# Two query units moved ahead of the value units, and the value tiles put on seven banks of PSUM

## The chip, the cores and the metric

One core of a Trainium2 chip runs the whole program. The metric is the device time of one launch in microseconds. The engines that matter are TensorE (PE in the profile; PEld is its loading of weights), VectorE (DVE), ScalarE (ACT), GpSimd (POOL), and SyncE (SP), which here only starts DMAs. Each engine works through its own list of instructions in order and waits at semaphores. PSUM, where TensorE puts its results, has eight banks of 512 float32 columns, `psum[:, 0]` to `psum[:, 7]`.

## The reference, cut to what matters

A two-layer trunk: an mLSTM layer with its SwiGLU, shared keys and values made from the residual stream, then a layer of differential attention with its SwiGLU. 512 prompt rows and 64 sample rows go through together (576 columns). The change touches the place where keys, values and the first queries are made:

```python
def _shared_kv(x, kv_g, w_k, w_v, k_g):
    h = _rms(x, kv_g)
    k = _rms((h @ w_k).reshape(B, T, A_HEADS, 2, A_DH), k_g)
    v = (h @ w_v).reshape(B, T, A_HEADS, 2 * A_DH)

def _diff_attention(xm, k_all, v_all, ...):
    q = _rms((xm @ w_q).reshape(B, T, A_HEADS, 2, A_DH), q_g) * (A_DH ** -0.5)
    ...
        s = jnp.einsum('bqhcd,bkhcd->bhcqk', qblk, k_all).astype(jnp.float32)
        p = jax.nn.softmax(jnp.where(mask, s + bias, NEG_BIG), axis=-1)
        a = p[:, :, 0] - lam * p[:, :, 1]
        return jnp.einsum('bhqk,bkhe->bqhe', a, v_all)
```

## The kernel before

**Units.** The weights come as a stream of units of 512 KB. A unit is loaded by SP into one of two `raw` buffers (L412, after the unit before it has been split), split by POOL into a high and a low part (`split_unit`, L594 and L596, after the unit two before it has been used), and multiplied by PE in three products (high by high, high by low, low by high). Units are numbered, and the parity of a number picks the buffer, the pair of banks and the semaphore `evac[0]` or `evac[1]` that counts units read out of PSUM. From `U_AK` = 93 on the order is: eight key units (93 to 100), eight value units (101 to 108), query units 0 to 7 (109 to 116), output units.

**Keys and queries.** `project` (L696) makes one unit for all 576 columns in two banks, 48 matmuls. VectorE scales it into `kf` (`kq_raw`, L2095), ScalarE squares (`kq_square`), PE sums the squares per head (`head_sums`, L1037, banks 6 and 7), VectorE reads the sums (`kq_mean`, L2102), ScalarE guesses the root (`kq_guess`) and VectorE refines and applies it (`kq_finish`, L1748 to L1752 and L2111) into `kt_sb` or `q_sb`. The sums of a unit stand after the product of the next one.

**Values.** `project_values` (L742) turns the product round: activations are loaded as weights and 512 columns of `w_v` move. For each half `nh` (four heads, four units) five row tiles `tt` collect in banks 0 to 4, 120 matmuls a half. At the end of a half ScalarE reads tiles 0, 1 and 4 (L1563) and VectorE tiles 2 and 3 (L2152) into `v_sb`. The second half uses the same five banks, so its first matmul waits for readers of the first half, and query unit 0 after it waits for banks 2 and 3.

**Attention.** After that 43 steps run, five to a head (four tiles of 128 prompt queries, one of the sample). In step g PE makes the scores of tile g (`att_scores`, L1056 to L1063), part of a later query unit (`query_part`, L1107, bank 7, its halves read by `query_first` L2164 and `query_second` L2170), turns the weights of tile g-2 (`att_turn`, L1143) and multiplies the values of tile g-3 (`att_values`, L1160). VectorE does `att_score(g)` (L2126 or L2131, then L2135) and `att_weight(g-1)` (L2192 to L2198), ScalarE `att_exp(g)`. For head h, in steps of head h-1, the query of head h is normed: `query_sums` (L1120, L1126), `query_z` and `query_guess` on ScalarE, `query_newton` (L2175, L2177) and `query_finish` (L2181, L2183) on VectorE. In head 0 this is the query of head 1, query unit 1; `query_part(2, ...)`, all 48 matmuls of query unit 2, stands in steps 0 to 2 of head 0, so steps 3 and 4 have no part of a query unit.

**Buffers.** `q_sb`, the score tiles and the tables of odd heads lie where the activations for keys and values lay (`act[1]`), so they are free only after the last value unit.

**DMAs of this stretch.** SP loads units up to query unit 2, waits for all keys and stores them (`out_k`, eight DMAs), loads query unit 3, then the tables of head 1 (`load_head(1)`: bias, cached keys and values), then stores the values (`out_vp`, `out_vs`), then loads query unit 4.

## Time and profile before

| | us |
|---|---|
| median of 3 runs (1552.51 to 1554.35) | 1552.8 |
| the profiled execution's own time | 1550.98 |
| span of that execution, first to last instruction | 1549.2 |
| PE busy in the span | 1494.4 |
| DVE busy / ACT busy / POOL busy | 855.8 / 418.2 / 750.7 |

A stretch is read by the chain of waits (what ended last, followed back), by the table of waits of one engine, and by the order in time of one engine's instructions. An instruction's line is that of `kernel.py`; where a helper makes it, all its uses share one line. Granted clock is the share of full speed that TensorE had.

### The profile page before, as it was taken

Reading aid. Unit: us, or ns where it says so; the run is one execution under the profiler, and the core shown is the slowest. Engines: PE = TensorE matmul, PEld = TensorE weight load, DVE = VectorE, ACT = ScalarE, POOL = GpSimd, SP = SyncE. Lnnn points to the kernel's source line nnn. Section 1 sums busy time; section 2 is a strip of 40 time slices with the busy share of each in tenths; the row PEclk is TensorE's granted clock in tenths of the full one; section 3 lists DMA queues with packets and bytes.
Section 4 is the critical chain, followed back from the end, with each engine's and each line's share of the span. In section 5 each row is a group of like instructions: output and inputs, shape, how many; then the busy total and the mean of one; then the engine's idle time right before and its main releaser. Section 6 shows DMA issues by size and latency. Waiting matters only on the chain.

```text
span 1549.2 us, 31662 instructions
## 1 busy us (share of the span) xinstructions
PE 1494.4 (96%) x12494; PEld 1410.9 (91%) x12494; DVE 855.8 (55%) x1517; ACT 418.2 (27%) x894; POOL 750.7 (48%) x456
## 2 busy tenths in 40 slices
PE   5999999999999999999999989998999999999998
PEld 4998898999999999999998777776999999999998
DVE  6503455544442144345574066787777579557587
ACT  4302444211110001112311046675321123111132
POOL 2445322545555545454544432433655565555554
PEclk8999999999999999999999989999999999999999
DMA  9455423443446333544222242122222223222222
GB/s 365 132 177 166 137 69 110 138 149 122 182 153 230 96 134 126 185 151 141 86 83 70 76 178 84 52 74 70 67 70 81 81 78 113 69 82 81 86 94 99
DMA packets 56954, 183.52 MB, mean 118 GB/s; under 512 B 6376, under 2 KB 8816, under 8 KB 56864
## 3 DMA queue, kind: packets, MB, share of 16 engines
q1 hardware_dynamic: 54528, 179.34, 34.5%
q10 hardware_dynamic: 2336, 2.92, 0.5%
q8 instruction: 63, 1.03, 0.3%
q14 instruction: 27, 0.22, 0.0%
HBM read 171.69 MB, written 10.55 MB: 118 GB/s over the span
## 4 chain that ended last, share of the span: by engine, by line
PE 88%; DVE 7%; issue 2%; ACT 2%; ACTq 0%; DMA 0%; SPq 0%; DVEq 0%
PE psum L696 58%; PE psum L742 7%; PE psum L938 7%; PE psum L707 3%; PE psum L1107 2%; PE psum L1197 2%; PE psum L944 1%; PE psum L1160 1%; PE psum L1056 1%; DVE sc L2126 1%; DVE tmp L1775 1%; PE psum L1147 1%; PE psum L1037 1%; PE psum L845 1%; DVE act_lo L1786 1%
## 5 line engine op out<-in xcount | busy, mean ns | idle before, releaser
L594 POOL TENSOR_SCALAR w_hi<-raw 128x1024 fp32r<-128x1024 f32 (+1 forms) x168 | 190.8, 1136 | 601.5 <-PE psum L696 481.6
L596 POOL TENSOR_TENSOR w_lo<-raw,w_hi 128x1024 fp32r<-128x1024 f32 (+1 forms) x168 | 434.4, 2586 | 14.0
L696 PE MATMUL psum<-act_hi,w_hi 128*128 128x288 f32 (+1 forms) x1952 | 426.8, 300 | 4.8 <-DVE act_lo L1786 1.9
L696 PE MATMUL psum<-act_lo,w_hi 128*128 128x288 f32 (+1 forms) x1952 | 420.2, 296 | 0.0
L696 PE MATMUL psum<-act_hi,w_lo 128*128 128x288 f32 (+1 forms) x1952 | 420.2, 297 | 0.0
L696 PEld LDWEIGHTS psum<-act_hi,w_hi 128*128 128x128 f32 x1952 | 315.8, 190 | 11.5 <-issue 5.8
L696 PEld LDWEIGHTS psum<-act_hi,w_lo 128*128 128x128 f32 x1952 | 315.9, 189 | 0.0
L696 PEld LDWEIGHTS psum<-act_lo,w_hi 128*128 128x128 f32 x1952 | 315.4, 189 | 0.0
L696 PE MATMUL psum<-hid_both,w_hi 128*128 128x288 f32 x704 | 122.6, 296 | 0.0
L696 PEld LDWEIGHTS psum<-hid_both,w_hi 128*128 128x128 f32 x704 | 103.6, 189 | 0.6 <-issue 0.6
L696 PE MATMUL psum<-hid_both,w_lo 128*128 128x288 f32 x352 | 75.4, 296 | 0.0
L1802 DVE SCALAR_TENSOR_TENSOR x<-psum,mod,x 128x288 f32 (+2 forms) x72 | 25.6, 411 | 89.9 <-PE psum L696 89.4
L938 PE MATMUL psum<-hid_both,w_ring 128*128 128x288 f32 x440 | 73.8, 295 | 0.0
L1829 DVE SCALAR_TENSOR_TENSOR tmp<-tmp,tiny 128x512 f32<-128x512 f32 (+1 forms) x44 | 71.6, 1666 | 2.5
L1824 DVE COPY tiny<-psum 128x2 f32<-128x2 f32 x22 | 3.5, 159 | 118.1 <-PE psum L696 118.1
L938 PE MATMUL psum<-mix_hi,w_ring 128*128 128x288 f32 x320 | 66.6, 295 | 2.0 <-DVE w_ring L2289 2.0
L2311 DVE SCALAR_TENSOR_TENSOR tmp<-tmp,tiny 128x512 f32<-128x512 f32 (+1 forms) x44 | 65.3, 1524 | 3.1 <-ACT tmp L1491 1.0
L742 PE MATMUL psum<-w_hi,act_hi 128*128 128x512 f32 x160 | 63.7, 398 | 3.1 <-DVE kf L2095 1.6
L1467 ACT ACTIVATE hid_both<-tmp 128x576 f32 (+1 forms) x22 | 15.1, 686 | 191.1 <-DVE tmp L1829 191.1
L938 PEld LDWEIGHTS psum<-hid_both,w_ring 128*128 128x128 f32 x440 | 63.6, 188 | 0.1
L742 PE MATMUL psum<-w_lo,act_hi 128*128 128x512 f32 x160 | 63.1, 395 | 0.0
L742 PE MATMUL psum<-w_hi,act_lo 128*128 128x512 f32 x160 | 63.1, 394 | 0.0
(336 smaller groups left out, 2343.6 us busy)
## 6 DMA issues: line engine op xcount, KB each, us to landing
raw<-in_w_stream SPq DMA_DIRECT2D x153, 512.0 KB, 3.6
ada_quad<-in_ada_w SPq DMA_DIRECT2D x48, 512.0 KB, 5.6
raw<-in_w_down SPq DMA_DIRECT2D x32, 704.0 KB, 4.4
ada_ring<-in_ada_w SPq DMA_DIRECT2D x32, 512.0 KB, 4.3
ada_first<-in_ada_w SPq DMA_DIRECT2D x8, 1024.0 KB, 16.4
line_rep<-line SPq DMA_DIRECT2D x8, 352.0 KB, 4.6
line<-line_rep SPq DMA_DIRECT2D x8, 352.0 KB, 5.1
x<-in_x SPq DMA_DIRECT2D x4, 576.0 KB, 5.4
```

The lines of the kernel that those rows point to most:

```text
L594: pool.tensor_scalar(hi, src, 1.0, 0.0, ALU.mult, ALU.add).then_inc(hi_split, 1)
L596: pool.tensor_tensor(lo, src, hi.bitcast(F32), ALU.subtract).then_inc(lo_split, 1)
L696: last = mm(psum[:, b + half, 0:n_cols], weights[wp][:, k, :], parts[ap][:, k, half * HT:half * HT + n_cols], start=(k == 0 and n == 0), s ...
L707: last = mm(by_unit(rows[r]), cs_col(k), w(k)[:, :, r], start=(k == 0), stop=(k == KT - 1))
L742: last = mm(psum[:, tt, :], parts[ap][:, k, t0:t0 + P], w, start=(k == 0 and n == 0), stop=(k == KT - 1 and n == 2))
L845: mm(psum[:, 2, j * P:(j + 1) * P], k[:, j * P:(j + 1) * P], q[:, j * P:(j + 1) * P], start=True, stop=True)
L938: last = mm(psum[:, bank, 0:HT], w_ring[:, (g + 2) % 4, wp, k, :], mixed(j, ap, k), start=(k == 0 and i == 0), stop=(stop and k == MK - 1 ...
L1107: last = mm(psum[:, 7, 0:n_cols], w_parts[u % 2][wp][:, j // 3, :], act[0][ap][:, j // 3, half * HT:half * HT + n_cols], start=(j == 0), s ...
L1197: last = mm(psum[:, 7 if n < 3 else c, 0:HT], w_parts[u % 2][wp][:, 4 * j + k, :], head_part(ap, k, half * HT, (half + 1) * HT), start=(k ...
L1802: last = stt(out=xs, in0=psum[:, 2 * s + half, a0:a1], scalar=mod[:, i * 2 + (8 * c + j), g:g + 1], in1=xs, op0=ALU.mult, op1=ALU.add)
L1829: last = stt(out=tmp[:, 5, a0:a1], in0=tmp[:, 3, a0:a1], scalar=shift_sb[:, 1, g:g + 1], in1=tmp[:, 4, a0:a1], op0=ALU.add, op1=ALU.mult)
L2311: last = stt(out=h[:, a0:a1], in0=tmp[:, 3, a0:a1], scalar=shift_sb[:, 1, g:g + 1], in1=tmp[:, 4, a0:a1], op0=ALU.add, op1=ALU.mult)
```

## The change

The first two query units are made right after the keys, ahead of the values. The order becomes: keys 93 to 100, query units 0 and 1 (`U_AQ0` = 101 and 102), values (`U_AV` = 103 to 110), query units 2 to 7 at their old numbers. The sums of query 0 and 1 (`head_sums(8)` and `head_sums(9)`) stand after the first and second value unit; ScalarE and VectorE norm both queries during the values, the way keys are normed. The last step, the multiplication into `q_sb` (`kq_scale`), waits for the last value unit because of the shared place: query 0 is written then, query 1 in step 2 of head 0. `query_sums`, `query_z`, `query_guess`, `query_newton` and `query_finish` no longer run in head 0.

The value tiles 0 to 4 go to banks 4, 5, 2, 3, 0 in the first half and 1, 6, 4, 5, 0 in the second, and each tile waits for the reader of its own bank (`values_free`). The first two steps' scores and the first turn wait for the readers of their own banks, and the wait for all values ahead of the attention is gone. SP's tables of head 1 wait for the last value unit, and the stores of the values for two more counts of `evac[1]`.

```diff
--- before.py
+++ after.py
@@ -61,7 +61,7 @@
 U_AK = U_FFN0 + 2 * FFN_HALF
-U_AV, U_AQ, U_AO = U_AK + 8, U_AK + 16, U_AK + 24
+U_AQ0, U_AV, U_AQ, U_AO = U_AK + 8, U_AK + 10, U_AK + 16, U_AK + 24
 U_FFN1 = U_AK + 32
@@ -77,7 +77,10 @@
     d = sum(1 for v in range(u) if is_down(v))
-    return d if is_down(u) else u - d
+    if is_down(u):
+        return d
+    moved = 8 if U_AQ0 <= u < U_AV else -2 if U_AV <= u < U_AQ + 2 else 0
+    return u - d + moved
@@ -100,6 +103,10 @@
 SPLIT3 = ((0, 0), (0, 1), (1, 0))
+V_BANKS = ((4, 5, 2, 3, 0), (1, 6, 4, 5, 0))
@@ -526,7 +533,7 @@
                 elif h == 1:
-                    sp.wait_ge(unit_done, U_AQ)
+                    sp.wait_ge(unit_done, U_AQ + 2)
                 else:
@@ -555,7 +562,7 @@
                 if h == 1:
-                    sp.wait_ge(evac[1], U_AQ // 2)
+                    sp.wait_ge(evac[1], (U_AQ + 2) // 2)
                     sp.wait_ge(v_tail, 4)
@@ -719,7 +726,7 @@
-            def project_values(u0, a, tails, ada0=None, between=None):
+            def project_values(u0, a, tails, ada0=None, between=None, free=None, banks=(range(TT), range(TT))):
@@ -731,15 +738,17 @@
                                 t0 = min(tt * P, T - P)
-                                if k == 0 and tt == 0:
+                                if k == 0 and free:
+                                    free(nh, tt)
+                                elif k == 0 and tt == 0:
                                     wait_evac(pe, u0 + 4 * nh + (u0 % 2))
-                                if k == 0 and tt == 2:
+                                elif k == 0 and tt == 2:
                                     wait_evac(pe, u0 + 4 * nh + 1 - (u0 % 2))
-                                if k == 0 and tt == 4 and tails + nh > 0:
+                                elif k == 0 and tt == 4 and tails + nh > 0:
                                     pe.wait_ge(v_tail, tails + nh)
...
                                     w = w_parts[s][wp][:, 4 * kk:4 * kk + 4].rearrange("p k c -> p (k c)")
-                                    last = mm(psum[:, tt, :], parts[ap][:, k, t0:t0 + P], w,
+                                    last = mm(psum[:, banks[nh][tt], :], parts[ap][:, k, t0:t0 + P], w,
                                               start=(k == 0 and n == 0), stop=(k == KT - 1 and n == 2))
@@ -1046,8 +1055,10 @@
                     pe.wait_ge(scored, g - 1)
+                elif g == 0:
+                    wait_evac(pe, U_AV + 4)
                 else:
-                    wait_evac(pe, U_AQ + 2 + g)
+                    pe.wait_ge(v_tail, 4)
                 b = 2 * ((g + 1) % 2)
@@ -1081,13 +1092,25 @@
             loop(pe, 3, key_pair)
+            project(U_AQ0, 0, act[0], shift=1, ready=(lo_ready[A_Q], 2))
+            head_sums(H - 1)
+            project(U_AQ0 + 1, 0, act[0], shift=1)
             pe.wait_ge(rcol_ready, 1)
-            project_values(U_AV, A_KV, 2)
-            head_sums(7)
-            project(U_AQ, 0, act[0], shift=1, ready=(lo_ready[A_Q], 2))
-            project(U_AQ + 1, 0, act[0], shift=1, k1=4)
-            head_sums(8)
-            project(U_AQ + 1, 0, act[0], shift=1, k0=4)
+            def values_free(nh, tt):
+                if (nh, tt) == (0, 2):
+                    wait_evac(pe, U_AV)
+                elif (nh, tt) == (0, 4):
+                    wait_evac(pe, U_AV + 1)
+                elif (nh, tt) == (1, 1):
+                    pe.wait_ge(kz_ready, H + 2)
+                elif (nh, tt) == (1, 2):
+                    wait_evac(pe, U_AV + 5)
+                elif (nh, tt) == (1, 4):
+                    pe.wait_ge(v_tail, 3)
+            project_values(U_AV, A_KV, 2, between=lambda n: head_sums(H + n) if n < 2 else None, free=values_free, banks=V_BANKS)
@@ -1095,7 +1118,7 @@
                     if n == 2:
-                        pe.wait_ge(kz_ready, H + 1)
+                        pe.wait_ge(kz_ready, H + 2)
                     else:
@@ -1131,6 +1154,8 @@
                     pe.wait_ge(at_ready, g)
+                else:
+                    wait_evac(pe, U_AQ + 2)
                 if qt == 0 and h + 1 < H:
@@ -1212,7 +1237,6 @@
-            pe.wait_ge(v_tail, 4)
             parts = iter(range(16))
@@ -1226,13 +1250,13 @@
                     query_part(p + 2, *((0, 8), (8, 16), (16, 24), (24, 36), (36, 48))[s])
-                if s == 1 and not late:
+                if s == 1 and p >= 1 and not late:
                     query_sums(p + 1)
...
                     att_sums(p - 1)
-                if s == 1 and not late:
+                if s == 1 and p >= 1 and not late:
                     query_sums_sample(p + 1)
@@ -1550,26 +1574,24 @@
             af(ycol, zcol, ACT.Abs_reciprocal_sqrt).then_inc(y0_ready, 1)
-            for c in range(H):
+            for c in range(H + 2):
                 if c >= 1:
...
                 kq_square(c, U_AK + c)
+            kq_guess(H + 1)
...
                     n = P if tt < 4 else TS
-                    last = af(v_sb[nh][0:n, tt, :], psum[r, tt, :], ACT.Copy, scale=rcol[r, tt:tt + 1])
+                    last = af(v_sb[nh][0:n, tt, :], psum[r, V_BANKS[nh][tt], :], ACT.Copy, scale=rcol[r, tt:tt + 1])
                     if tt == 1:
...
             att_values_out(1)
-            kq_guess(H - 1)
-            kq_square(H, U_AQ)
-            kq_guess(H)
@@ -1648,7 +1670,7 @@
                 p, s = divmod(g, 5)
-                queries, out = p + 1 < H, p >= 1
+                queries, out = 1 <= p < H - 1, p >= 1
                 if g >= 2:
@@ -1658,8 +1680,6 @@
                     z_sample(p - 1)
-                if g == 0:
-                    kq_square(H + 1, U_AQ + 1)
                 att_exp(g)
@@ -2097,18 +2117,25 @@
                 ve.wait_ge(kms_ready, c + 1)
-                if c >= 1:
+                if 1 <= c <= H:
                     ve.wait_ge(k_ready, c)
+                elif c > H:
+                    steps.wait()
                 ts_(as2(tmp[:, 2, :]), halves(6), EPS, None, ALU.add).then_inc(kz_ready, 1)
...
                 ve.wait_ge(ky_ready, c + 1)
-                steps(newton(tmp[:, 3, :], tmp[:, 2, :], tmp[:, 4, :], tmp[:, 5, :]))
+                root = tmp[:, 0 if c == H else 5, :]
+                steps(newton(tmp[:, 3, :], tmp[:, 2, :], tmp[:, 4, :], root))
+                if c < H:
+                    kq_scale(c, root)
+            def kq_scale(c, root):
                 steps.wait()
                 dst, g = (kt_sb[c][:, :], sml[:, S_KG:S_KG + 1]) if c < H else (q_sb[:, (c - H) % 2, :], qgs)
-                stt(out=dst, in0=kf[:, c % 2, :], scalar=g, in1=tmp[:, 5, :], op0=ALU.mult, op1=ALU.mult).then_inc(k_ready, 1)
+                stt(out=dst, in0=kf[:, c % 2, :], scalar=g, in1=root, op0=ALU.mult, op1=ALU.mult).then_inc(k_ready, 1)
@@ -2142,25 +2169,28 @@
             ve.wait_ge(rcol_ready, 1)
-            for c in range(1, H):
+            for c in range(1, H + 1):
                 kq_mean(c - 1)
...
                 kq_finish(c - 1)
+            kq_raw(H + 1, U_AQ0 + 1)
+            kq_mean(H)
+            kq_finish(H)
+            kq_mean(H + 1)
+            kq_finish(H + 1)
             for nh in range(2):
                 ve.wait_ge(unit_done, U_AV + 4 * nh + 4)
+                if nh == 1:
+                    kq_scale(H, tmp[:, 0, :])
                 for tt in (2, 3):
-                    last = ts_(v_sb[nh][:, tt, :], psum[:, tt, :], rcol[:, tt:tt + 1], None, ALU.mult)
+                    last = ts_(v_sb[nh][:, tt, :], psum[:, V_BANKS[nh][tt], :], rcol[:, tt:tt + 1], None, ALU.mult)
                 last.then_inc(evac[1], 2)
-            kq_mean(H - 1)
-            kq_finish(H - 1)
-            kq_raw(H, U_AQ)
-            kq_mean(H)
-            kq_finish(H)
-            kq_raw(H + 1, U_AQ + 1)
...
                 ve.wait_ge(q_half_mm, n - 1)
+                if n == 2:
+                    ve.wait_ge(k_ready, H + 1)
                 tt_(kf[:, n % 2, 0:HT], psum[:, 7, 0:HT], rstd[:, 0:HT], ALU.mult).then_inc(q_half_read, 1)
@@ -2255,9 +2285,11 @@
                     query_second(p + 2)
-                if s == 2 and p + 1 < H:
+                if g == 2:
+                    kq_scale(H + 1, tmp[:, 5, :])
+                elif s == 2 and 1 <= p < H - 1:
                     query_newton(p + 1)
-                elif s == 3 and p + 1 < H:
+                elif s == 3 and 1 <= p < H - 1:
                     query_finish(p + 1)
```

## Rows read from the trace of the kernel before

**Rows 1.** The page: busy time, share of the span and instructions of each engine.
```profile
PE 1494.4 (96%) x12494; PEld 1410.9 (91%) x12494; DVE 855.8 (55%) x1517; ACT 418.2 (27%) x894; POOL 750.7 (48%) x456
```
**Rows 2.** Waits of PE, 829 to 950: waiting line, releaser, us, times, longest.
```profile
PE psum L1143 <- DVE sc L2198: 3.0, 1, 3.0
PE psum L1107 <- DVE kf L2170: 1.9, 1, 1.9
PE psum L742 <- DVE kf L2095: 1.6, 1, 1.6
PE psum L742 <- ACT v_sb L1563: 1.5, 1, 1.5
PE psum L1107 <- DVE kf L2164: 1.4, 1, 1.4
PE psum L696 <- issue: 0.6, 1, 0.6
```
**Rows 3.** Chain that ended last, last keys to first attention: start, us, what.
```profile
823.21 6.42 PE psum L696 x48
...
832.21 28.12 PE psum L742 x120
...
860.42 1.28 ACT v_sb L1563 x2
...
889.93 0.97 PE psum L1037 x4
...
905.56 3.19 PE psum L1107 x24
```
**Rows 4.** VectorE in order of time, head 0: start, us, line, operation [idle before].
```profile
909.76 0.87 DVE L2135 TENSOR_SCALAR tiny<-tiny 128x2 f32<-128x2 f32 x1
...
914.76 0.56 DVE L2126 CUSTOM_DVE_ANT_0 sc<-psum,bias_p 128x384 f32<-128x384 f32 x1 [2.13 <-PE psum L1056]
...
917.17 0.76 DVE L2175 TENSOR_TENSOR q_norm<-q_norm 128x576 f32<-128x576 f32 x1
917.96 1.48 DVE L2177 SCALAR_TENSOR_TENSOR q_norm<-q_norm,q_norm 128x576 f32<-128x576 f32 x1
...
920.69 0.98 DVE L2135 TENSOR_SCALAR tiny<-tiny 128x2 f32<-128x2 f32 x1
...
922.82 0.75 DVE L2181 SCALAR_TENSOR_TENSOR q_norm<-q_norm,q_norm 128x576 f32<-128x576 f32 x1
923.61 0.82 DVE L2183 SCALAR_TENSOR_TENSOR q_sb<-kf,tiny,q_norm 128x576 f32<-128x576 f32 x1
...
926.71 0.45 DVE L2170 TENSOR_TENSOR kf<-psum,rstd 128x288 f32<-128x288 f32 x1
```
**Rows 5.** Line 2135 by itself: count, ns min/median/max, first and last start.
```profile
L2135 DVE TENSOR_SCALAR tiny<-tiny x40: 153/169/1628, 909.8 to 1082.8; 128x2 f32<-128x2 f32 x32, 128x1 f32<-128x1 f32 x8
```
**Rows 6.** GpSimd in order of time, head 0.
```profile
908.16 2.37 POOL L596 TENSOR_TENSOR w_lo<-raw,w_hi 128x1024 fp32r<-128x1024 f32 x1
...
917.48 1.35 POOL L594 TENSOR_SCALAR w_hi<-raw 128x1024 fp32r<-128x1024 f32 x1 [6.88 <-DMA raw<-in_w_stream]
918.92 2.73 POOL L596 TENSOR_TENSOR w_lo<-raw,w_hi 128x1024 fp32r<-128x1024 f32 x1
```
**Rows 7.** PE by stretches of 0.5 us: width, busy, granted clock, DMA share, GB/s.
```profile
921.00:921.50 0.50, 0.00 (x0) 0.94 0.00 0
...
931.50:932.00 0.50, 0.50 (x5) 0.82 0.00 0
```
**Rows 8.** Chain again, heads 1 and 2.
```profile
927.31 2.26 PE psum L1107 x8
...
933.59 0.97 PE psum L1120 x2
...
949.83 1.30 PE psum L1107 x8
...
954.59 1.13 PE psum L1120 x2
```

## Prediction

> **What bounds the kernel now.** I read the page first: PE is busy for 1494.4 of the 1549.2 us of the span and VectorE for 855.8 [rows 1], so most of the program is a queue of matmuls, and a change of order can only win where PE stands still or runs slowly. The next view is the table of PE's waits, asked for the stretch that the change touches, from the last keys to the end of head 0 [rows 2]. It shows six waits, 10.0 us together: 1.6 and 1.5 ahead of the two halves of the values, 0.6 ahead of query unit 0, and 1.4, 3.0 and 1.9 in head 0. The third view, the chain that ended last, puts these into order of time [rows 3]: last key unit, values from 832.21, a stop at 860.42 until ScalarE has read two tiles, second half, sums, two query units, and at 905.56 the first piece of query unit 2, with which head 0 begins. I call that moment A and count head 0 from it. It ends for my purpose when PE takes up query unit 3 at 927.31 [rows 8], 21.75 us after A.
>
> In head 0 the bound changes. VectorE's instructions in order of time [rows 4] show idle time (2.13) ahead of the third score tile at 914.76, and none from there until 926.71 + 0.45 = 927.16, where PE's wait of 1.9 ends. So VectorE sets the end of these 12.4 us, and PE's waits of 3.0 and 1.9 are its queue seen from PE. Up to 914.76 PE and the reading of bank 7 set the pace.
>
> The granted clock is the last view [rows 7]. It falls from 2.4 to 1.2 GHz at 921.47 (0.94 is the mean of a half microsecond: 0.06 us of it at half), in a half microsecond that holds no matmul, and is back at 931.7. The cost shows in the same piece of work in two heads [rows 8]: from the first matmul of the next query unit to its sums takes 933.59 - 927.31 = 6.28 us in head 1 and 954.59 - 949.83 = 4.76 in head 2. So the low clock costs 1.5 us.
>
> **The change, part by part.** *The block from the last key to A.* Query unit 0 now follows the keys in banks 2 and 3, which were read a unit ago, so the 1.6 has no counterpart: the wait for the last key's reader (VectorE, L2095) now lies behind a product of 6.42 us [rows 3]. The first value tiles use banks 4 and 5, which nobody holds; tiles 2 to 4 come 6 matmuls later, at 28.12 / 120 = 0.234 us each [rows 3], that is 1.4 us, and wait for `kq_raw` of query unit 1, one VectorE pass of 0.76 by the like instruction L2175 [rows 4]: covered. At the middle, tiles 0 and 1 use banks 1 and 6, free for long; tile 2 needs bank 4, which ScalarE gives up with its second tile. That is the stop of 1.5 [rows 2], and 1.4 us of matmuls now lie over it: 0.1 is left. The 0.6 ahead of query unit 0, which I take to be VectorE's reading of banks 2 and 3, is gone, since what follows the values writes bank 7. Together 3.7 removed, 0.1 kept. Added is one `head_sums`, 0.97 [rows 3], for query 1. The two query units themselves are 96 matmuls in either place. Net 3.7 - 0.1 - 0.97 = 2.6 us. If ScalarE's reading were not covered, 1.5 would return; below that I see no gain.
>
> Moved with the units: the norms of query 0 and 1 on ScalarE and VectorE now lie beside the 56 us of values, where both engines have nothing but the reading of tiles. POOL splits each unit while PE does the one before it: 1.35 + 2.73 us at the longest [rows 6] against 6.42 + 0.97. SP's loads keep their sequence; its eight stores of keys move ahead by their wait for the last key, now done long before, so they leave the queue before the tables of head 1 are asked for. That wait, for the last value unit, delays nothing else but the value stores and the load of query unit 4.
>
> *Head 0 until the third score tile.* `query_sums(1)` with its sample part goes: 0.97 by the same line in head 1 [rows 8]. The 1.4 us of waiting for `query_first` [rows 2] has VectorE's tiny L2135 in it, at 0.87 us [rows 4] against a median of 0.169 [rows 5]; it ends with GpSimd's split of query unit 3 (908.16 + 2.37 = 910.53, rows of GpSimd) [rows 6]. Changed, that unit is loaded before the values end and split from the moment they end, so it should be over some 4 us after A, when this L2135 comes: 0.7 gained, with 0 and 1.4 as ends. `kq_scale` of query 0, 0.82 as L2183 [rows 4], stands behind the last value unit on VectorE, with the reading of two value tiles behind it; over both lies PE's first piece of query unit 2, 3.19 us [rows 3]. Without that cover it would cost 0.82. Sum here 1.7.
>
> *Head 0 from the third score tile on.* VectorE loses L2175, L2177, L2181 and L2183: 0.76 + 1.48 + 0.75 + 0.82 = 3.8 us [rows 4]. L2177 has the size of L2175, so 0.7 of its 1.48 is a wait for GpSimd, which splits query unit 4 at that moment [rows 6]; the work proper is 3.1. It gains `kq_scale` of query 1, 0.82. Net 2.3 us.
>
> *What takes the place of it.* The split of query unit 4 stays in head 0. Before, it began at 917.48, A + 11.9, when its load had landed [rows 6]; the load is queued behind the tables of head 1 and the value stores, which now start only at A, though with the key stores out of their way. I take A + 11 to A + 14. Before, it cost VectorE 0.7 (L2177) and 0.8 (L2135 at 920.69: 0.98 against 0.169) [rows 4, 5]. Now VectorE's stretch without idle time begins at 914.76 - 905.56 - 1.7, or A + 7.5, and without any block takes 12.4 - 2.3 - 1.5 = 8.6, to A + 16.1, with the weights of tile 2 and 3 in the middle of it. If both GpSimd instructions block it, the most is 1.35 + 2.73 = 4.1 [rows 6]; if none does, 0. I take 2.5: the sum less one score tile and a little, which read PSUM and go on. That is 1.0 worse than the 1.5 of before, with -1.5 and +2.6 as ends. By the Trainium skill (SBUF — State Buffer, "Who interferes with whom") an instruction of VectorE with two inputs in SBUF, or in a two-port mode, is shut out for the whole GpSimd instruction; the 0.87 and 0.98 agree [rows 4], and taking the rule at its full 4.1 instead of my 2.5 the gain below would be 4.0 instead of 5.6.
>
> *The sum.* 2.6 + 1.7 + 2.3 - 1.0 = 5.6 us. The profiled execution took 1550.98, 1.8 under the median of 1552.8; 5.6 off gives 1545.4 and 1547.2. I forecast on the median. After head 0 everything waits only for what came before it, so I let the gain pass to the end.
>
> **The rivals.** *A, the forecast: the split blocks VectorE as above, PE stands still for some 1.7 and 3.0 us late in head 0, and the clock falls again for about as long.* 1547.2. For it: the load's path through one queue, and that steps 3 and 4 still have no part of a query unit.
>
> *B, the clock holds.* If the split is early or late enough, VectorE reaches its last piece at A + 16, PE's gaps stay near the 1.5 us which did no harm at 860 [rows 2], and the 1.5 of rows 8 is gained as well: 1552.8 - 5.6 - 1.5 = 1545.7, and with no block at all 2.5 lower, 1543.2. Against it: between the last matmuls of query unit 2, at about A + 9, and those of unit 3 there is still nothing dense. The Trainium skill (TensorE: Matmul & The Clock Gate, "HAM oscillation — how this bites in real kernels") tells of short bursts between longer waits that bring the clock down each time; that speaks for A, and the fall at 921.47 agrees [rows 7].
>
> *C, head 0 does not get shorter.* ScalarE takes the turned weights of tile 0 before the third exponential, and that turn stands on PE behind the last piece of query unit 2; if this order, or the tables of head 1, asked for only at A, ends head 0, VectorE's 2.3 and the 1.7 are given back and only the block remains: 1552.8 - 2.6 = 1550.2. Against it: rows 4 show VectorE, not ScalarE, without idle time.
>
> *D, slower: the clock stays low through head 1.* Place: from the start of query unit 3. Price: 0.5 us for each us at half speed. In the kernel before it lasted 931.7 - 927.31 = 4.4 us into the dense work [rows 7, 8]. Through all of head 1 (949.83 - 927.31 = 22.5 us) it would take 0.5 x 18.1 = 9 us more: 1556.2. It decides from 5.6 / 0.5 = 11 us of extra low clock. Against it: it came back at once under the same work.
>
> **How the numbers follow.** A 0.58, B 0.26, C 0.12, D 0.04. A's own range is 1545.7 to 1549 (the ends of the split and of `query_first`). I take 1543.8 to 1549.6: it holds A, nearly all of B and not C and D. About 0.2% (3.1 us) is what a measurement of this kernel can tell from no change, so faster means under 1549.7: A and B with a little of C, 0.86; the rest of C is within it, 0.10; D 0.04.
>
> **What would show it.** In the new profile PE should have no wait over 0.3 us between the keys and the last value, and A should come 2.6 us earlier. VectorE's four query lines should first appear in head 1. PE should start query unit 3 some 18.7 us after A (16 if nothing blocks, 21.7 if C). GpSimd's split of query unit 4 should begin 11 to 14 us after A with a lengthened L2135, L2196 or L2198 beside it. Low clock between the third step and query unit 3 speaks for A, full clock for B. I am wrong if a new wait stands ahead of the scores of head 1, or if the head after it gives the time back.

## The result and the profile after

The changed kernel takes 1542.84 us (median of four executions, 1541.32 to 1544.19), the kernel before 1553.57 beside it (1552.51 to 1554.79). The ratio is 0.993, with a 95% interval of 0.9913 to 0.9948: faster by 10.7 us, where I forecast 5.6. The time lies 1 us below the low end of my range. The profiled execution took 1543.44 us, with a span of 1541.7.

The page's busy line answers to [rows 1]. No engine lost work worth the name (PE has 2.8 us more, 1497.2 against 1494.4), so the gain is time in which PE stood still.

```profile
PE 1497.2 (97%) x12494; PEld 1414.4 (92%) x12494; DVE 858.0 (56%) x1518; ACT 416.1 (27%) x891; POOL 751.5 (49%) x456
```

The waits of PE from 820 to 950 us (waiting line, releaser, us in total, times, longest) answer to [rows 2]:

```profile
PE psum L1130 <- DVE kf L2200: 2.1, 1, 2.1
PE psum L1143 <- ACT ksq L1568: 0.9, 2, 0.5
PE psum L1130 <- DVE kf L2194: 0.8, 1, 0.8
PE psum L1168 <- DVE sc L2228: 0.6, 1, 0.6
```

All of them belong to the attention. The three stops around the values (1.6, 1.5, 0.6) are gone, and of the wait of 3.0 in head 0 there is 0.6 left. The chain that ended last (start, us, what) answers to [rows 3, 8]:

```profile
825.08 6.42 PE psum L703 x48
...
862.20 15.35 PE psum L751 x66
877.57 26.74 PE psum L751 x114
904.31 3.19 PE psum L1130 x24
...
921.15 2.26 PE psum L1130 x8
...
927.26 1.13 PE psum L1143 x2
...
943.64 1.30 PE psum L1130 x8
```

The last key unit is at 825.08. The row at 904.31 is the moment A, the one at 921.15 query unit 3. With [rows 3, 8] this gives the account of the stretch:

| piece | before | after | difference | forecast |
|---|---|---|---|---|
| last key unit to A | 82.35 | 79.23 | -3.1 | -2.6 |
| A to query unit 3 | 21.75 | 16.84 | -4.9 | -3.0 |
| query unit 3 to unit 4 (head 1) | 22.52 | 22.49 | 0 | 0 |

The stretch gave 8.1 us. The two profiled executions differ by 1550.98 - 1543.44 = 7.5: that of after reaches the last key unit 1.9 us later (825.08 against 823.21) and gains 1.3 behind query unit 4. Of the 1.9, some 1.5 are a fall of the clock at 268.7 us, 3.4 us long, which that of before doesn't have: from one split of weights on GpSimd (259.88) to the next (275.16) it takes 15.28 us, and the same stretch takes 13.73 in a second trace of the changed kernel (a2_after), where the clock held. The medians differ by 10.7. The missing 3.2 is where the two profiled executions stand: that of before 2.6 below its median, that of after 0.6 above. So two things were left to explain: why head 0 gave 1.9 us more than I forecast, and why the profiled execution of before was shorter than most.

For the first, VectorE in order of time in head 0, which answers to [rows 4] (start, us, line, operation, idle time before):

```profile
908.52 0.17 DVE L2162 TENSOR_SCALAR tiny<-tiny 128x2 f32<-128x2 f32 x1
...
911.87 0.56 DVE L2153 CUSTOM_DVE_ANT_0 sc<-psum,bias_p 128x384 f32<-128x384 f32 x1 [1.09 <-PE psum L1067]
...
914.07 0.81 DVE L2138 SCALAR_TENSOR_TENSOR q_sb<-kf,tiny,tmp 128x576 f32<-128x576 f32 x1
...
919.15 1.42 DVE L2228 SCALAR_TENSOR_TENSOR sc<-sc,tiny 128x512 f32<-128x512 f32 x1
...
920.56 0.44 DVE L2200 TENSOR_TENSOR kf<-psum,rstd 128x288 f32<-128x288 f32 x1
```

The third score tile comes at A + 7.56 (9.20 before), and from it to the end of L2200 VectorE needs 921.00 - 911.87 = 9.13 us (12.40 before). One instruction in this stretch is longer than its like: L2228 at 1.42. GpSimd's instructions of the same stretch, answering to [rows 6]:

```profile
904.50 1.58 POOL L601 TENSOR_SCALAR w_hi<-raw 128x1024 fp32r<-128x1024 f32 x1 [3.35 <-issue]
906.16 2.38 POOL L603 TENSOR_TENSOR w_lo<-raw,w_hi 128x1024 fp32r<-128x1024 f32 x1
...
918.98 1.05 POOL L601 TENSOR_SCALAR w_hi<-raw 128x1024 fp32r<-128x1024 f32 x1 [8.96 <-DMA raw<-in_w_stream]
920.11 2.67 POOL L603 TENSOR_TENSOR w_lo<-raw,w_hi 128x1024 fp32r<-128x1024 f32 x1
```

Query unit 3 is split from A + 0.2 and done at A + 4.2, the moment VectorE's tiny L2162 comes, which takes 0.17. Query unit 4 is split from A + 14.7, when VectorE has only L2228 left in head 0 that it can hold up. (The tiny L2162 of the next tile, at 921.45, is held too, 1.36 us; it is not on the chain.) The stretches of 1 us (width, PE busy, granted clock, DMA share, GB/s) answer to [rows 7]:

```profile
920.00:921.00 1.00, 0.00 (x0) 0.84 0.00 0
921.00:922.00 1.00, 0.85 (x3) 0.50 0.00 0
...
924.00:925.00 1.00, 1.00 (x10) 0.95 0.00 0
```

The clock falls to 1.2 GHz about 920.7, after a stretch without matmuls, and is back at 2.4 GHz about 924.1: 3.4 us instead of the 10.2 of [rows 7].

### The profile page after: what moved, and what is told of

Read it like the earlier page. It is cut to its first block, busy times and chain, and to the rows that moved or that the text cites. A ratio compares the mean times of both kernels' runs of the same rounds, so it can differ in the third digit from the quotient of the medians.

```text
span 1541.7 us, 31661 instructions
## 1 busy us (share of the span) xinstructions
PE 1497.2 (97%) x12494; PEld 1414.4 (92%) x12494; DVE 858.0 (56%) x1518; ACT 416.1 (27%) x891; POOL 751.5 (49%) x456
## 4 chain that ended last, share of the span: by engine, by line
PE 89%; DVE 6%; ACT 2%; issue 2%; ACTq 0%; DMA 0%; SPq 0%; DVEq 0%
PE psum L703 59%; PE psum L751 7%; PE psum L947 7%; PE psum L714 3%; PE psum L1130 2%; PE psum L1222 2%; PE psum L953 1%; PE psum L1067 1%; DVE sc L2153 1%; PE psum L1185 1%; DVE tmp L1795 1%; PE psum L1046 1%; PE psum L1172 1%; PE psum L854 1%; DVE act_lo L1806 1%
## 5 line engine op out<-in xcount | busy, mean ns | idle before, releaser
L1491 ACT ACTIVATE hid_both<-tmp 128x576 f32 (+1 forms) x22 | 15.1, 686 | 191.2 <-DVE tmp L1849 191.2
```

## The experiments

Two questions ran through them: whether the gain is the sum of the pieces that the stretch shows, and what GpSimd's split and the clock have to do with head 0. Of the changed kernel and its variants the edit is shown against the changed kernel. "Head 0" is the time from A to query unit 3 in the run's own trace. Lines are those of the run's own kernel, so the same instruction can have another number in another run (the last step of query 1 is L2138 in the changed kernel, L2140 in e4_early_split).

**The changed kernel once more.**

> The changed kernel once more, to see how far single executions of it lie apart. Theory 1 (the two traces tell the whole gain: 8.0 us between the last key unit and query unit 3 of head 1): the median gain over more runs comes out at 8 us, and head 0 takes 16.8 us again from the last value matmul to query unit 3, with VectorE held up once, for about 0.7 us. Theory 2 (the gain is larger than the stretch shows, 10.7 us as the first medians say): the median gain stays above 10 us, and the stretch of the new trace is shorter than 111.2 us from the last key unit to query unit 4, or another stretch has shrunk.

1543.41 us (1541.76 to 1546.85), ratio 0.9925 (0.9906 to 0.9943). Chain:

```profile
902.74 3.19 PE psum L1130 x24
...
919.74 2.05 PE psum L1130 x8
```

Head 0 is 17.0 (16.84 before it), and the split of query unit 4 begins at 917.58, A + 14.84. So the stretch repeats within 0.2 us, and the gain of the medians is 11.4 us here: the surplus over the stretch is not a chance of the first four executions. No stretch of the changed kernel has shrunk for it, as theory 2 had it. The 17 executions of the kernel before that ran beside it lie between 1551.05 and 1559.93; none was as short as the profiled one.

**The kernel before once more, twice, for its own spread.**

> The kernel before once more, for a second trace of it. Its 17 executions lie between 1551.1 and 1559.9 us, and the longer ones have the lower mean clock. Theory 1 (the spread is time at 1.2 GHz, and head 0 is where it starts): the second trace has the same work with the same waits, to 1 us, and where it is longer, the stretch of low clock after the third step is longer by some 3 us for each 1.5 us of time, or there is one more such stretch. Rival (the spread lies in transfers): a longer wait at a load of weights or tables, at the full clock.

> The kernel before a third time, to the same question: time at 1.2 GHz in head 0 (theory 1), or waits for transfers at the full clock (rival).

They took 1557.76 and 1552.81 us. The first shows what a longer execution does. Its chain, GpSimd, VectorE and the waits of PE:

```profile
907.56 3.19 PE psum L1107 x24
...
932.84 2.26 PE psum L1107 x8
```

```profile
909.98 1.05 POOL L594 TENSOR_SCALAR w_hi<-raw 128x1024 fp32r<-128x1024 f32 x1 [6.03 <-DMA raw<-in_w_stream]
911.11 2.34 POOL L596 TENSOR_TENSOR w_lo<-raw,w_hi 128x1024 fp32r<-128x1024 f32 x1
```

```profile
911.76 1.80 DVE L2135 TENSOR_SCALAR tiny<-tiny 128x2 f32<-128x2 f32 x1
```

```profile
922.98 2.78 DVE L2177 SCALAR_TENSOR_TENSOR q_norm<-q_norm,q_norm 128x576 f32<-128x576 f32 x1
```

```profile
PE psum L1143 <- DVE sc L2198: 4.1, 1, 4.1
PE psum L1107 <- DVE kf L2164: 2.3, 1, 2.3
```

Head 0 is 25.3 instead of 21.75 us, 2.4 of the difference ahead of the third score tile and 1.1 behind it. The load of query unit 3 landed later, so its split began at A + 2.4 (A + 1.4 in b3_before, whose head 0 is 22.2). One us later, and it held the tiny L2135 until its own end, 1.80 us instead of 0.87. PE then stood still for 2.3 us instead of 1.4, and the clock fell:

```profile
913.00:914.00 1.00, 0.11 (x1) 0.89 1.06 414
...
917.00:918.00 1.00, 1.00 (x5) 0.90 1.02 309
...
927.00:928.00 1.00, 0.00 (x0) 0.72 0.00 0
...
937.00:938.00 1.00, 1.00 (x6) 0.66 0.00 0
```

It fell at 913.8 for 3.4 us, a time when it held before, and once more at 927.4 for 10.2. With everything later, the split of query unit 4 met other instructions too: L2175 took 1.39 us and L2177 2.78, for some 0.76 of work each, 2.7 us lost where [rows 4] have 1.5. In the changed kernel the split of query unit 3 is over before VectorE can meet it, and none of the nine traces of the new order shows this long head 0; my sum, made on an execution without it, couldn't hold that. Head 0 is not all of it: of the 6.8 us by which this span is longer than that of [rows 1], 3.5 lie in head 0, 2.0 ahead of the last key unit, where the clock fell at 268 us as in the profiled changed kernel, and 1.1 behind query unit 4.

**The order alone, with the value tiles in few banks and the stop at the middle back.**

```diff
-V_BANKS = ((4, 5, 2, 3, 0), (1, 6, 4, 5, 0))
+V_BANKS = ((4, 5, 2, 3, 0), (4, 5, 2, 3, 0))
...
-elif (nh, tt) == (1, 1):
-    pe.wait_ge(kz_ready, H + 2)
+elif (nh, tt) == (1, 0):
+    wait_evac(pe, U_AV + 5)
 elif (nh, tt) == (1, 2):
-    wait_evac(pe, U_AV + 5)
+    wait_evac(pe, U_AV + 4)
```

The first tile of the second half now waits for ScalarE's tiles, the third for VectorE's; the wait of the first scores changes with it (left out here).

> The two query units ahead of the values, but both halves of the values on the same five banks, so that the second half waits for ScalarE's first two tiles as before. Theory 1 (block and head 0 add up): the stop of about 1.5 us between the halves comes back and nothing else; 1.4 us slower than the changed kernel, head 0 unchanged at about 16.8 us. Rival (the banks also carry something in head 0, whose scores no longer wait for readers): 2 us or more slower than the changed kernel, with a wait ahead of the first scores.

1542.93 us (1542.77 to 1546.31), ratio 0.9926 (0.9908 to 0.9943). The stop is back:

```profile
PE psum L751 <- ACT v_sb L1588: 1.5, 1, 1.5
```

Yet the median is that of the changed kernel, where I had expected 1.4 us more. In this trace the split of query unit 4 began at A + 15.05, by then past VectorE's last long instruction, so head 0 was 16.17 us, 0.7 shorter than in the changed kernel, which hides half of the stop. What is left lies below what the medians can tell. So the order carries the gain; the 1.5 us of the banks shows in the trace alone.

PE's last wait in head 0 is 1.4 us here, and the clock fell all the same, at about 919.2 for 3.4 us (stretches of 5 us):

```profile
PE psum L1130 <- DVE kf L2200: 1.4, 1, 1.4
```

```profile
915.00:920.00 5.00, 2.98 (x24) 0.92 0.28 97
920.00:925.00 5.00, 5.00 (x29) 0.74 0.01 3
```

The piece from query unit 3 to its sums takes 925.87 - 919.82 = 6.05 us, as in the changed kernel (6.11).

**The banks alone, with the queries behind the values as before.** Against the kernel before:

```diff
-project_values(U_AV, A_KV, 2)
+project_values(U_AV, A_KV, 2, free=values_free, banks=V_BANKS)
+project(U_AQ, 0, act[0], shift=1, ready=(lo_ready[A_Q], 2), k1=4, evac_of=U_AV + 4)
+wait_evac(pe, U_AQ + 1)
 head_sums(7)
-project(U_AQ, 0, act[0], shift=1, ready=(lo_ready[A_Q], 2))
+project(U_AQ, 0, act[0], shift=1, ready=(lo_ready[A_Q], 2), k0=4)
+pe.wait_ge(v_tail, 4)
```

> The order of the kernel before, with the value tiles on seven banks and query unit 0 waiting for its own banks' readers alone; the sums of the last key stand in the middle of query unit 0. Theory 1: the waits of 1.6, 1.5 and 0.6 us go, head 0 stays at 21.7 us; 3.3 to 3.7 us faster than the kernel before. Rival (the order is needed for the banks to pay): under 2 us faster, since VectorE reaches the norm of query 0 no earlier and head 0 waits for it.

1553.22 us (1551.88 to 1557.08), ratio 0.9991 (0.9979 to 1.0003): no difference that this run resolves, where I had expected 3.3 to 3.7 us. In its trace A comes 2.4 us earlier after the last key unit, with a new stop of 1.5 ahead of the sums, and head 0 has its long form:

```profile
903.38 3.19 PE psum L1126 x24
...
928.81 2.26 PE psum L1126 x8
```

That is 25.4 us. The banks save time in the block, and in this trace the stage behind it gave it all back.

**Idle matmuls into PE's gap.** Twelve are added ahead of query unit 3, into a bank that nobody reads.

```diff
+if g == 5:
+    pe.wait_ge(lo_split, U_AQ + 4)
+    for i in range(12):
+        mm(psum[:, 6, 0:HT], w_parts[0][0][:, i % KT, :], act[0][0][:, i % KT, 0:HT], start=(i == 0), stop=(i == 11))
```

> The changed kernel with twelve idle matmuls (288 columns, into bank 6, which nobody reads) ahead of query unit 3 in step 5, where PE stands still for 2.1 us: they add work and no result. Theory 1 (the low clock is 1.3 to 1.5 us of head 1): they keep the clock at 2.4 GHz or raise it earlier, the piece from query unit 3 to its sums takes 4.8 us instead of 6.1, and the whole is 1.0 to 1.4 us faster than the changed kernel. Rival (the clock falls for what lies before, and the matmuls only stand in the way): same piece 6.1 us, the whole 0 to 1 us slower.

1541.74 us (1540.81 to 1542.65), ratio 0.9912 (0.9895 to 0.9928). The clock never falls in head 0, and the piece from query unit 3 to its sums is 924.55 - 919.78 = 4.77 us, where the changed kernel has 927.26 - 921.15 = 6.11:

```profile
919.78 1.31 PE psum L1130 x8
...
924.55 1.12 PE psum L1143 x2
```

So the low clock at the start of head 1 still costs the changed kernel 1.3 us, and matmuls that compute nothing buy it back. In both traces GpSimd's split also holds the tiny instruction of the tile that follows (L2162 at 1.36, here L2166 at 1.39), so that hold-up is not the difference. The medians agree in sign and size (1.7 under a2_after, which ran beside it), but the intervals of the ratios overlap.

**The same in the kernel before.** Sixteen idle matmuls ahead of the third turn (g == 4) and twelve ahead of query unit 3.

```diff
+def fill(n):
+    pe.wait_ge(lo_split, U_AQ + 4)
+    for i in range(n):
+        mm(psum[:, 6, 0:HT], w_parts[0][0][:, i % KT, :], act[0][0][:, i % KT, 0:HT], start=(i == 0), stop=(i == n - 1))
```

> The kernel before with idle matmuls (288 columns, into bank 6, read by nobody) in the two longest stops of head 0: sixteen ahead of the turn of tile 2, where PE stands still 3.0 to 4.1 us, and twelve ahead of query unit 3. They add work and no result. Theory 1 (part of the change's gain is time at 1.2 GHz that its shorter stops save, some 3 us of the 11): the stretch of low clock after the third step goes, head 1 loses 1.5 us, the longest executions go too, and the median falls by 2 to 4 us below the kernel before, at its own order. Rival (the low clock of head 0 costs nothing, as VectorE sets the pace there): within 1 us of the kernel before.

1551.46 us (1550.34 to 1556.9), ratio 0.9987 (0.9976 to 0.9998). The time that an execution spends at 1.2 GHz can be worked out as twice the share by which its mean granted clock is short of 1, times the span: the median is 18.6 us here, 27.9 in the kernel before. Some 2 us came back, with an interval from 0.3 to 3.7. So the clock is some part of what an execution of the kernel before loses; how large a part, this run leaves open. Its trace is of the longest of the eleven executions (1556.9) and has the long head 0, 25.5 us, with the split of query unit 3 at A + 2.0. There the fill did not keep the clock: it fell at 913.5 for 3.4 us, ahead of both fills, and at 930.5, amid the second, but for 3.4 us instead of the 10.2 of b2_before, and from query unit 3 to unit 4 it took 21.37 us instead of 22.65. So the fill shortens the low clock; the collision stays.

**The split of query unit 4 five us earlier.** Its load is asked for ahead of the value stores.

```diff
-load_unit(U_AQ + 2 + h) if h < H - 2 else load_out(h - (H - 2))
+if h != 2:
+    load_unit(U_AQ + 2 + h) if h < H - 2 else load_out(h - (H - 2))
...
+    load_unit(U_AQ + 4)
```

> The changed kernel with the load of query unit 4 issued ahead of the value stores, so that GpSimd splits it from the end of query unit 2 on, about 9.4 us after the last value matmul, instead of 14.7. Theory 1 (when the split falls decides what VectorE loses; this was the forecast's 2.5 us): kq_scale of query 1 and the next short L2162 are held up, 1.8 to 2.4 us together, and query unit 3 starts 17.9 to 18.7 us after the last value matmul instead of 16.8; 1 to 2 us slower than the changed kernel. Rival (the split hardly costs VectorE anything wherever it falls): 16.5 to 17 us, the same time.

1543.91 us (1542.67 to 1545.45), ratio 0.9933 (0.9919 to 0.9947). GpSimd and VectorE:

```profile
912.44 1.24 POOL L603 TENSOR_SCALAR w_hi<-raw 128x1024 fp32r<-128x1024 f32 x1 [3.28 <-PE psum L1132]
913.76 2.73 POOL L605 TENSOR_TENSOR w_lo<-raw,w_hi 128x1024 fp32r<-128x1024 f32 x1
```

```profile
912.69 1.59 DVE L2140 SCALAR_TENSOR_TENSOR q_sb<-kf,tiny,tmp 128x576 f32<-128x576 f32 x1
914.20 0.68 DVE L2155 CUSTOM_DVE_ANT_0 sc<-psum,bias_p 128x512 f32<-128x512 f32 x1
...
915.53 0.98 DVE L2164 TENSOR_SCALAR tiny<-tiny 128x2 f32<-128x2 f32 x1
```

The split begins at A + 9.5, in the middle of VectorE's stretch without idle time, and costs it 0.8 (L2140, 0.81 when free) and 0.8 (L2164, 0.17 when free): 1.6 us of GpSimd's 4.0. Head 0 is 920.64 - 902.92 = 17.72, 0.9 longer than in the changed kernel, which is 1.6 less the 0.67 that L2228 lost there. The clock fell at 918.9, after a wait of 2.1 us, for 6.8 us, and the piece to the sums takes 6.64. The median is 0.5 above a2_after's, in the same sense but not resolved.

**The split of query unit 4 behind head 0.**

```diff
+if h == 1:
+    pool.wait_ge(weighted, 6)
```

> The changed kernel with GpSimd's split of query unit 4 held back until the weights of step 5 are done, so that nothing of it lies in head 0. Theory 1: VectorE's L2228 takes 0.75 instead of 1.42 us, query unit 3 starts 16.1 us after the last value matmul, 0.7 us earlier; the whole is 0.5 to 1.5 us faster than the changed kernel, the more so if the clock holds. Rival (head 0 waits for something else): 16.8 us as now, the same time.

1542.22 us (1541.17 to 1544.36), ratio 0.9927 (0.9913 to 0.9942). VectorE's last long instruction and the chain:

```profile
917.48 0.75 DVE L2230 SCALAR_TENSOR_TENSOR sc<-sc,tiny 128x512 f32<-128x512 f32 x1
```

```profile
902.62 3.19 PE psum L1132 x24
...
918.81 1.30 PE psum L1132 x8
...
923.56 1.12 PE psum L1145 x2
```

Nothing is held, and head 0 is 16.19 us, with 4.75 to the sums: the clock holds. The stretch in which it fell in e1_order_only:

```profile
915.00:920.00 5.00, 2.98 (x24) 1.00 0.15 59
```

PE's last wait is 1.4 instead of 2.1 us, but that doesn't explain it: e1_order_only has the same head 0 (16.17), the same 1.4 and the same 2.98 us of matmuls in this stretch. What made the difference is not shown. The trace is 0.65 + 1.36 = 2.0 us ahead of the changed kernel's; the median is 0.6 to 1.2 ahead, within the spread.

**Query unit 2 in smaller pieces over all steps of head 0.**

```diff
-if s < 3:
-    query_part(2, 12 * s + 12, 12 * s + 24)
+query_part(2, *((24, 28), (28, 32), (32, 40), (40, 48))[s - 1])
```

> The changed kernel with the last 24 matmuls of query unit 2 dealt out over steps 1 to 4 of head 0 as 4, 4, 8 and 8 instead of 12 and 12 in steps 1 and 2. Theory 1 (early in head 0 PE sets the pace, late VectorE does, and the low clock comes from the empty steps 3 and 4): VectorE starts the third tile 1.0 us earlier, query unit 3 starts 15.5 to 16.3 us after the last value matmul, the clock holds in head 1, the whole is 1.5 to 2.5 us faster than the changed kernel. Rival (the matmuls in steps 3 and 4 stand ahead of the turns and values and delay them): 16.8 us or more, the same time or slower.

1541.2 us (1538.45 to 1543.93), ratio 0.9914 (0.99 to 0.9928):

```profile
904.29 3.19 PE psum L1130 x24
...
919.35 1.30 PE psum L1130 x8
...
924.10 1.12 PE psum L1143 x2
```

Head 0 is 15.06 us. VectorE's idle 1.09 ahead of the third score tile is gone (it comes at A + 6.50 instead of 7.56), because fewer of the unit's matmuls stand ahead of that tile on PE; some of them now stand late in head 0, where PE had nothing, its last wait is 0.8 us, and the clock holds.

**Both: small pieces and the late split.**

> e6's dealing out of query unit 2, and GpSimd's split of query unit 4 held back until the weights of step 5 are done. Theory 1: both gains add, query unit 3 starts 15.0 to 15.4 us after the last value matmul at the full clock; 2.0 to 3.0 us faster than the changed kernel. Rival (after the spreading VectorE waits for PE, and the split no longer matters): as e6.

1540.74 us (1539.63 to 1542.78), ratio 0.9914 (0.9901 to 0.9928); head 0 is 15.06 again. The late split added nothing in the trace, since in e6_spread the split fell behind head 0 anyway (919.38, A + 15.1). This is the shortest median of all, 2.7 us under a2_after's, though not run beside it; the traces give 1.8 for head 0 and 1.3 for the clock, and the intervals of the ratios overlap.

**The late split with the fill.**

> The changed kernel with the late split and the twelve idle matmuls ahead of query unit 3. Theory 1 (one costs VectorE 0.7 us, the other keeps the clock, independent of each other): query unit 3 starts 16.2 us after the last value matmul and the next piece takes 4.8 us; 1.5 to 2.2 us faster than the changed kernel. Rival (without the late split's hold-up the clock holds by itself): no faster than the late split alone.

1541.37 us (1540.69 to 1543.54), ratio 0.9914 (0.9901 to 0.9927). Head 0 is 16.56 us and the piece to the sums 4.52, together 21.08 against 20.94 in e5_late_split. Where the clock holds already, the fill only adds its own matmuls.

## Why the prediction was right and where it failed

The parts of the gain came where I had put them; two steps were wrong in size, the cost of one collision and the step from one execution to the median, and together they put the time below my range.

*The block, forecast 2.6, measured 3.1.* Right, by its own steps. All three stops are gone; the one at the middle left 0 where I kept 0.1, the two query units take 12.90 us where they took 13.11, and the values 56.0 where they took 56.2. e1_order_only brings the middle stop back at its old price of 1.5.

*Head 0 to the third score tile, forecast 1.7, measured 1.64.* Right: the added 0.97 of sums is gone from here, and PE's wait for the first piece is 0.8 instead of 1.4, with the tiny instruction at 0.17. The cover for `kq_scale` of query 0 held: 0.82 at the start of PE's first piece.

*VectorE's work after it, forecast 2.3.* The four query lines are in head 1, as forecast. The stretch became 3.3 us shorter: 2.3 of work as forecast, 0.8 of collisions (next point), and 0.2 that I can't assign.

*The split of query unit 4, forecast 2.5 us at A + 11 to 14: wrong in both.* The load landed at A + 14.7, and the split cost 0.67. That is the first failed step, a term with the right mechanism and a wrong size: collisions went from 1.5 to 0.7 instead of to 2.5, so head 0 ended at 16.84 instead of 18.7. I had worked out 16.1 for the case without any block, and e1_order_only and e5_late_split gave 16.17 and 16.19. The price depends on what the split meets: 0.67 at A + 14.7, 1.6 at A + 9.5 (e4_early_split), where VectorE gets its turn between GpSimd's two instructions and a tile read from PSUM runs on beside them (0.68 us), and 2.7 in b2_before, where two instructions in a row are held. A split that begins at A + 11 to 14 in the changed kernel wasn't run, so whether 2.5 would have been right there stays open.

*The clock.* Rival A said that it falls again for as long, rival B that it holds. It fell, for 3.4 us instead of 10.2, and head 1 gained next to nothing in the profiled pair (6.11 against 6.28). The stops late in head 0 that A expected to be 1.7 and 3.0 us were 0.6 and 2.1. B's condition, gaps near 1.5 us, is not enough: with 1.4 the clock held in e5_late_split and fell in e1_order_only. With a last wait of 0.9 us or less it held (e3_fill, e6_spread, e7_spread_late, e8_late_fill).

*Rivals C and D.* Head 0 got shorter by more than the forecast, and there was no low clock through head 1: neither came.

*The range.* The ends that I named for A, 2.5 and 1.6 on the split and 0.7 on `query_first`, give 1544.0 to 1549.5 and not 1545.7 to 1549. That B's corner, no block and full clock, stood at 1543.2, close to the result, is luck: the block cost 0.67, and the clock fell in both traces of the changed kernel.

*The step from the sum to the median: the second failure.* I took 5.6 off the profiled 1550.98 and off the median of 1552.8 alike. The sum belongs to that one execution, and it was a short one: the 44 further executions of before lie between 1551.05 and 1559.93 with a median of 1553.99, 3.0 above it. From the last key unit to query unit 4 the three traces of the kernel before take 126.6, 130.3 and 127.1 us, the two of the changed kernel 118.6 and 118.5: the stretch gives 8.1 to 11.7 us, and my pair of traces stands near its low end. Two things that the change shortens stand behind longer executions. One is the long head 0, 3.5 us more in b2_before than in [rows 3, 8]; of the traces with the old order, three of five (b2_before, e2_banks_only, f1_before_fill) show it. The other is the low clock, which I had left out of the sum: in its median execution the kernel before spends 27.9 us at 1.2 GHz, the changed one 18.5 to 20, and over the 44 executions a fit gives 0.37 us for each us of it (correlation 0.67), so 8.5 x 0.37 = 3.1 us as an estimate. A fit is not a cause, and not all of this time costs something: the profiled execution of the changed kernel lacks the 10.2 us or more of low clock that every other trace has within its first 34 us, and yet it comes to the split at 259.9 no earlier than a2_after. The two overlap, since the long head 0 has a second fall of the clock. Against the clock as the whole cause: the profiled execution of before has a mean clock of 0.992, that is 24.8 us at 1.2 GHz, for which the fit gives 1553.8 and not 1551.0. I hold its short head 0, and a full clock at 268 us, for the likelier reasons that it was short, but how often each form comes in executions without a trace wasn't measured, so the split of the 3 us between them stays open.

## What to carry to other kernels

Make the sum on several traced executions, and ask of each wait what happens if the transfer behind it lands a microsecond later; a change that takes the meeting place away can take long executions away that the one trace doesn't show. Price a collision of two engines instruction by instruction, by what the held engine has in its queue at that moment (0.67, 1.6 and 2.7 us here), not by the whole length of the other engine's work (3.7 to 4.0). Where PE has short gaps between small matmuls, look whether real work from a neighbouring step can be moved into them: in e6_spread head 0 became 1.8 us shorter, and the clock held in it.

## What the runs showed that I had not expected

A VectorE instruction on a tile of 128 x 2 elements takes 0.17 us alone and up to 2.10 when it meets GpSimd's split (L2135 in b3_before); its size doesn't say what it costs. It waits for the end of the GpSimd instruction that is running, and no further: in e4_early_split L2140, held from 912.69, is done at 914.28, half a microsecond into GpSimd's second instruction, which began at 913.76. The Trainium skill (SBUF — State Buffer, "Who interferes with whom") says that an instruction of VectorE with two inputs in SBUF contends with a GpSimd instruction that reads SBUF, and that whichever began first keeps the other out for its whole length; L2140 at 1.59 agrees, and the score tile of 0.68 beside it, with one input in PSUM, was not held.

The clock fell in waits of 2.3 us (b2_before) and 2.1 us (the changed kernel) between small matmuls, but the length of the wait alone does not decide it. Two pairs of traces have the same matmuls and the same wait and differ: 1.4 us at the end of head 0, with a fall in e1_order_only and none in e5_late_split, and 1.5 us at 266, with a fall in the profiled changed kernel and none in a2_after. So an execution can be some 1.5 us longer by a fall that another execution of the same kernel doesn't have, and one trace doesn't tell how often it comes. A wait in which the clock falls costs more than its own length: in the changed kernel it brought 1.36 us more in the work behind it than in e5_late_split.
